# Expert down weights loaded from ScalarE's queue instead of SyncE's, in a two-layer streaming encoder

## The chip, the cores and the metric

One core of one Trainium2 chip runs the whole program. The metric is the device time of one execution in microseconds; every kernel is run several times and the median is quoted. Engines are called TensorE (PE), VectorE (DVE), ScalarE (ACT), GpSimd (POOL) and SyncE (SP). SyncE only issues transfers and waits. The transfers themselves are carried out by 16 DMA engines, fed through queues. SBUF is the on-chip memory of 128 partitions, PSUM the banks that TensorE writes.

## The reference

Two layers are computed for 512 prompt tokens and 64 sample tokens of width 1024, all in float32. Layer 0 has a mixer of pooling and sparse attention, layer 1 a gated mixer; behind each mixer stands a mixture of 32 experts, of which every token takes two inside one of four groups. Only the experts matter for this change:

```python
def expert_block(args):
    xb, e = args
    return (jax.nn.silu(xb @ w_gate[e]) * (xb @ w_up[e])) @ w_down[e]
```

`w_gate[e]` and `w_up[e]` are 1024 x 256, `w_down[e]` is 256 x 1024: three matrices of 1 MB (1024 KB) for each expert and layer. The results of a token's two experts are weighted by their gates and added to the token's row.

## The kernel before, in words

The program is written engine by engine. Each engine has its own list of instructions, in order, and engines meet only at semaphores: an instruction raises one when it is done, another engine waits until it has reached a number.

**The expert stage** (one for each layer, `experts(l)` on every engine). Each of the 32 experts has a block of 64 token slots; two experts are handled together as a *pair*, so there are 16 pairs, 0 to 15, and `overflow` pairs behind them for experts with more than 64 tokens. With these inputs there is one overflow pair in layer 1 and none in layer 0. For pair i, the engines do this:

- GpSimd gathers the pair's 128 rows from memory (`gather`, L567), by an indirect transfer in its own queue, two pairs ahead.
- TensorE transposes the rows of the next pair (`turned`, L1619), ScalarE copies the transposed rows out of PSUM.
- TensorE multiplies with the gate and up weights (`up`, L1599 to L1604, 32 matmuls) and raises `s_gud`. Before, it waits until all four loads of the pair's gate and up weights are counted on `s_wgu` (L1626).
- ScalarE applies Silu (L849), VectorE multiplies by the up half (L1203), TensorE transposes the hidden rows, VectorE copies them (L1207).
- TensorE multiplies with the down weights (`down`, L1611 to L1617, 16 matmuls) and raises `s_dd`. Before, it waits for the two down loads on `s_wd` (L1637).
- ScalarE and VectorE copy one half each of the output to SBUF (L855, L1211), and GpSimd scatters it to memory by another indirect transfer (`scatter`, L574).

TensorE's order is: gate and up of pair i, transposes of the rows of i+1, transposes of the hidden rows of i, down of i, then gate and up of i+1. On ScalarE, `rest(i, b, g)` (L845) does the Silu of pair i, the copies of the turned rows of i+1, and the copy of half of the output of i.

**Where the weights lie.** A pair needs 4 MB of gate and up weights and 2 MB of down weights. There are two buffers for a pair, `wgu[0]`/`wdn[0]` and `wgu[1]`/`wdn[1]`, in the array `ring`, and a third one that is used once in each layer, for pair 2 (`wgu[2]` in `dw`, `wdn[2]` in `hT`). Pairs 0, 1 and 2 are loaded before the stage begins. Pair 3 follows pair 0 in buffer 0, pair 4 follows pair 1 in buffer 1, pair 5 follows pair 3 in buffer 0, and from there on odd pairs use buffer 0 and even pairs buffer 1.

**Who issues the loads.** All of them are issued by SP, in the order in which `experts(l)` on SP writes them (L378 to L398). `gu(i, b, used)` waits until `s_gud` says that the gate and up matmuls of the buffer's last user are done and then issues four loads of 1 MB; `dn(i, b, used)` waits until `s_dd` says the same of its down matmuls and issues two. The order in SP's program, and so in its queue, is gate and up of 3, down of 3, gate and up of 4, down of 4, and so on to gate and up of 15, down of 15. Behind them SP issues, in layer 0, two dense weight loads of 2 MB for the next mixer (`dense(7)`, `dense(8)`, L399 to L401); in both layers it then takes care of overflow pairs, whose six loads go to buffer 1 once the down matmuls of pair 14 are done (L403 to L415), and of reloading the scattered rows for `combine` (L423). ScalarE issues no transfers before the change.

Of the kernel before, what the change touches and what calls it, by code (L numbers as in the profile page):

```python
# [36 lines left out]
PAIRS = NE * BLK // P  # L37
# [58 lines left out]
def build(nc, a, out):  # L96

    es = ExitStack()
    with es:
# [68 lines left out]
        wdn = [ring[:, 12288 * b + 8192:12288 * b + 12288].rearrange("p (e c n) -> p e c n", e=2, c=2) for b in range(2)]  # L168
# [115 lines left out]
        s_wd = [[sem(f"down_loaded{l}{b}") for b in range(3)] for l in L2]  # L284
# [4 lines left out]
        s_hte, s_dd, s_yea, s_yed = sem("hiddenT"), sem("down_done"), sem("y_by_act"), sem("y_by_dve")  # L289
# [42 lines left out]
        def _(sp):  # L332
            def dense(q):
                if q >= 2:
                    sp.wait_ge(s_dwf, q - 1)
                if q == 2:
                    src = a["par_w_in"][0, :, 0:PW_].rearrange("(p c) n -> p c n", c=C)
                elif q < 5:
                    lo = PW_ + order(q)
                    src = a["par_w_in"][0, :, lo:lo + QC].rearrange("(p c) n -> p c n", c=C)  # L340
                elif q < 7:
                    src = a["par_w_out"][0, :, (q - 5) * 512:(q - 4) * 512].rearrange("(c p) n -> p c n", c=C)
                elif q < 11:
                    lo = [1024, 1536, 0, 512][q - 7]
                    src = a["gm_w_in"][0, :, lo:lo + 512].rearrange("(p c) n -> p c n", c=C)
                else:
                    src = a["gm_w_out"][0, :, (q - 11) * 512:(q - 10) * 512].rearrange("(c p) n -> p c n", c=C)
                sp.dma_start(dw[:, q % 2, :, 0:src.shape[2]], src).then_inc(s_dw[q % 2], 16)
# [13 lines left out]
            def gate_ups(l, e0, dst, signal, ks=(0, 1)):  # L362
                for k in ks:
                    for i, w in enumerate(("moe_w_gate", "moe_w_up")):
                        sp.dma_start(dst[:, k, i], a[w][l, bass.ds(e0 + k, 1)]  # L365
                                     .rearrange("e (p c) n -> p (e c) n", c=C)).then_inc(signal, 16)

            def downs(l, e0, dst, signal):
                for k in range(2):
                    sp.dma_start(dst[:, k], a["moe_w_down"][l, bass.ds(e0 + k, 1)]  # L370
                                 .rearrange("e (p c) n -> p (e c) n", c=2)).then_inc(signal, 16)
# [6 lines left out]
            def experts(l):  # L378

                def gu(i, b, used):  # L380
                    sp.wait_ge(s_gud, used + PAIRS * l)
                    gate_ups(l, 2 * i, wgu[b], s_wgu[l][b])

                def dn(i, b, used):
                    sp.wait_ge(s_dd, used + PAIRS * l)
                    downs(l, 2 * i, wdn[b], s_wd[l][b])

                gu(3, 0, 1)
                dn(3, 0, 1)
                gu(4, 1, 2)  # L390
                dn(4, 1, 2)
                with sp.Fori(2, PAIRS // 2 - 1) as r:
                    gu(2 * r + 1, 0, 2 * r)
                    dn(2 * r + 1, 0, 2 * r)
                    gu(2 * r + 2, 1, 2 * r + 1)
                    dn(2 * r + 2, 1, 2 * r + 1)
                gu(PAIRS - 1, 0, PAIRS - 2)
                dn(PAIRS - 1, 0, PAIRS - 2)  # L398
                if l == 0:  # L399
                    for q in (7, 8):  # L400
                        dense(q)  # L401

                sp.wait_ge(s_ovf, l + 1)  # L403
                npairs = sp.value_load(ovf[0:1, NOV + 1:NOV + 2], min_val=0, max_val=NOV // 2)
                with sp.If(npairs > 0):
                    with sp.Fori(0, npairs) as m:
                        sp.wait_ge(o_d[l], m + 1)
                        es_ = [sp.value_load(ovf[0:1, bass.ds(2 * m + k, 1)], min_val=0, max_val=NE - 1) for k in range(2)]
                        for k, e in enumerate(es_):
                            for i, w in enumerate(("moe_w_gate", "moe_w_up")):  # L410
                                sp.dma_start(wgu[1][:, k, i], a[w][l, bass.ds(e, 1)]
                                             .rearrange("e (p c) n -> p (e c) n", c=C)).then_inc(o_wgu[l], 16)
                        for k, e in enumerate(es_):
                            sp.dma_start(wdn[1][:, k], a["moe_w_down"][l, bass.ds(e, 1)]
                                         .rearrange("e (p c) n -> p (e c) n", c=2)).then_inc(o_wd[l], 16)  # L415
                with sp.Else():
                    pass
# [59 lines left out]
            third_pair(0, 0)  # L477
            load_gain(2)
            experts(0)
            combine(0)  # L480

# [26 lines left out]
            downs(1, 2, wdn[1], s_wd[1][1])  # L508
            load_gain(4)
            experts(1)  # L510
            combine(1)
            for j in range(NT):
# [137 lines left out]
        def _(act):  # L650
            def copy(dst, src, scale=1.0):
                return act.activation(dst, src, ACT.Copy, scale=scale)  # L652
# [72 lines left out]
            for task in tasks:  # L725
                if task[0] == "proj":
                    proj_copy(task[1], task[2])
                elif task[0] == "pool":
                    m = task[1]
                    g, n = m // 2, UNIT[task]  # L730
# [7 lines left out]
                elif task[0] == "state":  # L738
                    n = UNIT[task]
# [3 lines left out]
                elif task[0] == "map":  # L743
                    g, n = task[1], UNIT[task]
# [10 lines left out]
                elif task[0] == "turn":  # L755
                    i = task[1]
# [15 lines left out]
                else:  # L772
                    u = task[1]
                    b = IDX_TILES[u // NIH]
# [57 lines left out]
            def experts(l):  # L832
                act.wait_ge(s_nrm4, l + 1)
                act.activation(gex[:, :, :], ls[:, :, 0:4], ACT.Exp)
                act.activation(gsm[:, :, 1:2], gdf[:, :, 0:1], ACT.Exp).then_inc(s_ge, 1)

                def turned(i, b, first=False):
                    act.wait_ge(s_xt, i + 1 + PAIRS * l)
                    if not first:
                        act.wait_ge(s_gud, i - 1 + PAIRS * l)  # L840
                    for k in range(2):
                        ins = copy(xT[:, b, 4 * k:4 * k + 4, :], ps[k][:, :].rearrange("p (c t) -> p c t", c=4))
                    ins.then_inc(s_xte, 1)

                def rest(i, b, g, first=False, last=False):  # L845
                    act.wait_ge(s_gud, i + 1 + PAIRS * l)
                    if not (first and b == 0):
                        act.wait_ge(s_hh, i + PAIRS * l)
                    act.activation(sg, ps[2 + b][:, 0:FE], ACT.Silu).then_inc(s_sg, 1)  # L849
                    if not (last and b == 1):  # L850
                        turned(i + 1, 1 - b, first and b == 0)
                    act.wait_ge(s_dd, i + 1 + PAIRS * l)
                    if not first:
                        act.wait_ge(s_sc[l][b], 16 * g)
                    copy(yb[:, b, 512:1024], ps[7][:, :]).then_inc(s_yea, 1)  # L855

                act.wait_ge(s_gat, l + 1)
                turned(0, 0, True)
                rest(0, 0, 0, True)
                rest(1, 1, 0, True)  # L860
                with act.Fori(1, PAIRS // 2 - 1) as r:
                    rest(2 * r, 0, r)
                    rest(2 * r + 1, 1, r)
                rest(PAIRS - 2, 0, PAIRS // 2 - 1)
                rest(PAIRS - 1, 1, PAIRS // 2 - 1, last=True)
                act.wait_ge(s_ovf, l + 1)
                npairs = act.value_load(ovf[0:1, NOV + 1:NOV + 2], min_val=0, max_val=NOV // 2)
                with act.If(npairs > 0):
                    with act.Fori(0, npairs) as m:
                        act.wait_ge(o_t[l], m + 1)  # L870
                        for k in range(2):
                            ins = copy(xT[:, 0, 4 * k:4 * k + 4, :], ps[k][:, :].rearrange("p (c t) -> p c t", c=4))
                        ins.then_inc(o_te[l], 1)
                        act.wait_ge(o_gu[l], m + 1)
                        act.activation(sg, ps[2][:, 0:FE], ACT.Silu).then_inc(o_sg[l], 1)
                        act.wait_ge(o_d[l], m + 2)
                        act.wait_ge(o_fr[l], m + 1)
                        copy(yb[:, 0, 512:1024], ps[7][:, :]).then_inc(o_y[l], 1)
                with act.Else():
                    pass  # L880

            experts(0)
            act.activation(eps[:, 2:3], eps[:, 0:1], ACT.Sqrt)
            split(7)
# [879 lines left out]
```

## Time and profile before

| what | value |
|---|---|
| median of 3 runs | 1137.75 us (1133.67 to 1138.25) |
| the profiled execution | 1137.98 us, of which the span that the profile covers is 1136.1 us |
| busy share of the span: TensorE, VectorE, ScalarE, GpSimd | 81%, 32%, 24%, 16% |
| mean granted TensorE clock | 0.916 of full speed |
| moved by all queues | 279.19 MB, mean 246 GB/s |
| moved by the hardware queue that SP issues to | 259.68 MB |
| expert stage of layer 0, first gate and up matmuls to last down matmuls | 343.6 to 587.5 us |
| expert stage of layer 1, the same with the overflow pair | 836.8 to 1099.7 us |

How to read it: the busy share of an engine is a mean over stages with different limits, so it does not say what a stage is worth. The chain of work that ended last is followed back from the last instruction, each step to what released it; the stretches give busy time, granted clock and transfer rate for a part of the span. A DMA issue on SP is the time in which the issue is made, and "to landing" is the time from there until the semaphore has been counted up by it. The engines that carry one transfer count separately, and two transfers that share a semaphore are counted together.

### The profile page before, as it was taken

To read this page: it belongs to the slowest core of one execution; us is meant where nothing else is said; L and a number is where in the kernel's file an instruction comes from. 1 tells how busy PE (TensorE), PEld (TensorE's weight loads), DVE (VectorE), ACT (ScalarE), POOL (GpSimd) and SP (SyncE) were. 2 spreads that over 40 slices of the span, in tenths; PEclk is the share of its full clock that TensorE was granted. 3 is DMA by queue.
4 is the path that set the end of the run, shared out by engine and by line. 5 is a ranking of instruction groups with operands and counts; after the bars stand their busy time and mean duration, and the time that the engine had idled before them with its cause. 6 is when DMAs were issued, how large, how long until landed. Compare 5 with 4: busy or idle time off the path is not lost.

```text
span 1136.1 us, 12504 instructions
## 1 busy us (share of the span) xinstructions
PE 925.9 (81%) x4500; PEld 517.2 (46%) x4500; DVE 361.4 (32%) x902; ACT 274.2 (24%) x580; POOL 184.5 (16%) x260
## 2 busy tenths in 40 slices
PE   6999989999929997778756999999569987778750
PEld 4566545455524433233225789978424433233220
DVE  3048994343360110011029164423421110010017
ACT  4132234455402111011024432312211111011012
POOL 0000710000011221110102433330012211110110
PEclk9999998999958999899886999999669999999895
DMA  8210133400378999999976322045669999999926
GB/s 263 89 59 1 59 124 128 169 19 19 145 294 324 370 419 422 421 421 418 420 255 193 107 61 100 25 201 204 250 230 415 375 421 421 421 421 419 387 111 230
DMA packets 65784, 279.19 MB, mean 246 GB/s; under 512 B 14813, under 2 KB 21853, under 8 KB 39242
## 3 DMA queue, kind: packets, MB, share of 16 engines
q1 hardware_dynamic: 55946, 259.68, 58.1%
q0 software_dynamic: 9792, 18.90, 4.5%
q8 instruction: 29, 0.48, 0.2%
q14 instruction: 17, 0.14, 0.0%
HBM read 269.28 MB, written 26.03 MB: 260 GB/s over the span
## 4 chain that ended last, share of the span: by engine, by line
PE 58%; DMA 23%; DVE 7%; ACT 4%; POOL 4%; issue 3%; SPq 1%; POOLq 0%; ACTq 0%; DVEq 0%
DMA ring<-in_moe_w_up 20%; PE bank L1602 16%; PE bank L1336 12%; PE bank L1325 8%; PE bank L1301 5%; PE bank L1707 5%; PE bank L1615 4%; PE bank L1384 3%; PE bank L1448 1%; PE bank L1496 1%; POOL mid L548 1%; DVE mid L951 1%; SPq L365 1%; PE bank L1463 1%; PE bank L1722 1%
## 5 line engine op out<-in xcount | busy, mean ns | idle before, releaser
L1602 PE MATMUL bank<-ring,mid 128*64 128x512 f32 x992 | 249.2, 660 | 57.5 <-DMA ring<-in_moe_w_up 53.6
L1602 PEld LDWEIGHTS bank<-ring,mid 128*64 128x64 f32 x992 | 84.0, 151 | 219.6 <-issue 207.7
L652 ACT ACTIVATE mid<-bank 128x512 f32<-128x512 f32 (+6 forms) x182 | 84.7, 508 | 265.1 <-PE bank L1615 124.1
L1301 PE MATMUL bank<-con,mid 128*128 128x128 f32 (+2 forms) x614 | 97.3, 299 | 48.5 <-DVE mid L951 32.7
L1615 PE MATMUL bank<-ring,mid 128*64 128x512 f32 x496 | 113.3, 597 | 18.6 <-issue 12.9
L1301 PEld LDWEIGHTS bank<-con,mid 128*128 128x128 f32 (+2 forms) x614 | 80.2, 186 | 94.8 <-issue 49.2
L1203 DVE TENSOR_TENSOR mid<-mid,bank 128x256 f32<-128x256 f32 x32 | 13.5, 421 | 312.3 <-ACT mid L849 312.3
L1336 PE MATMUL bank<-dw,hT 128*128 128x402 f32 (+1 forms) x384 | 105.4, 458 | 0.6 <-PE bank L1336 0.6
L849 ACT ACTIVATE mid<-bank 128x256 f32<-128x256 f32 x32 | 12.3, 385 | 287.4 <-PE bank L1602 287.4
L1336 PEld LDWEIGHTS bank<-dw,hT 128*128 128x128 f32 (+1 forms) x384 | 57.6, 177 | 41.4 <-issue 7.2
L1615 PEld LDWEIGHTS bank<-ring,mid 128*64 128x64 f32 x496 | 39.0, 136 | 71.6 <-issue 71.6
L1336 PE MATMUL bank<-dw,ring 128*128 128x512 f32 (+1 forms) x192 | 69.5, 533 | 0.3 <-PE bank L1336 0.3
L564 POOL COPY six<-tab 128x2 int32 (+1 forms) x32 | 5.7, 178 | 374.7 <-DVE mid L1211 374.7
L1211 DVE COPY mid<-bank 128x512 f32<-128x512 f32 x32 | 22.1, 691 | 122.8 <-PE bank L1615 122.8
L585 POOL TENSOR_TENSOR dw_low<-dw,dw_high 128x2048 fp32r<-128x2048 f32 x10 | 47.9, 4813 | 72.8 <-ACT dw_high L652 72.8
L652 ACT ACTIVATE ring<-bank 128x128 f32<-128x128 f32 (+5 forms) x76 | 30.5, 425 | 100.0 <-PE bank L1336 61.7
L564 POOL COPY gix<-tab 128x2 int32 (+1 forms) x34 | 7.5, 220 | 266.7 <-DVE tab L1179 259.7
L677 ACT ACTIVATE mid<-x 128x1024 f32<-128x1024 f32 (+1 forms) x25 | 26.4, 1056 | 60.7 <-DVE x L1236 29.2
L571 POOL DMA_INDIRECT mid<-h_rows,gix x34 | 35.8, 1054 | 18.0 <-issue 18.0
L1336 PEld LDWEIGHTS bank<-dw,ring 128*128 128x128 f32 (+1 forms) x192 | 26.6, 172 | 25.4 <-issue 21.2
L578 POOL DMA_INDIRECT y_rows<-mid,six x32 | 32.2, 1007 | 17.4 <-issue 17.4
L1325 PE MATMUL bank<-dw_high,hT_high 128*128 128x512 f32 (+1 forms) x80 | 32.2, 403 | 2.1 <-POOL dw_low L585 1.7
(203 smaller groups left out, 1167.4 us busy)
## 6 DMA issues: line engine op xcount, KB each, us to landing
ring<-in_moe_w_gate SPq DMA_DIRECT2D x62, 1024.0 KB, 12.2
ring<-in_moe_w_up SPq DMA_DIRECT2D x62, 1024.0 KB, 15.6
ring<-in_moe_w_down SPq DMA_DIRECT2D x62, 1024.0 KB, 17.9
dw<-in_gm_w_in SPq DMA_DIRECT2D x4, 2048.0 KB, 19.8
ring<-y_rows SPq DMA_DIRECT2D x8, 1024.0 KB, 7.8
dw<-in_par_w_in SPq DMA_DIRECT2D x4, 1608.0 KB, 9.1
dw<-in_par_w_out SPq DMA_DIRECT2D x2, 2048.0 KB, 8.4
hT<-in_moe_w_down SPq DMA_DIRECT2D x4, 1024.0 KB, 13.5
```

Source lines behind the costliest of these rows:

```text
L571: pool.indirect_dma_start(xg[:, b, :], None, h_rows[l], bass.IndirectOffsetOnAxis(ap=gix[:, b, 0:1], axis=0), bounds_check=T - 1, oob_is_e ...
L578: pool.indirect_dma_start(y_rows[l], bass.IndirectOffsetOnAxis(ap=six[:, b, 1:2], axis=0), yb[:, b, :], None, bounds_check=2 * T - 1, oob_ ...
L585: pool.tensor_tensor(dwl[:, q % 2, 4 * k:4 * k + 4, :], part, high[q - 7][:, 4 * k:4 * k + 4, :].bitcast(F32), ALU.subtract).then_inc(s_lo, 1)
L652: return act.activation(dst, src, ACT.Copy, scale=scale)
L677: act.activation(junk[0:ROWS[j], :], x[0:ROWS[j], j, :], ACT.Square, scale=D ** -0.5, accum_out=st[0:ROWS[j], j:j + 1]).then_inc(s_ssq, 1)
L1301: return pe.transpose(dst, src, ident[0:k, 0:k])
L1325: ins = pe.matmul(acc, left[:, c, cols], right[:, c, :], start=(c == 0 and n == 0), stop=(c == C - 1 and n == 2))
L1336: ins = pe.matmul(acc, left(c), cols, start=(c == 0), stop=(c == C - 1))
L1384: ins = pe.matmul(unit_bank(n)[:, 0:HALF], dw[:, 0, c, g * P:(g + 1) * P], hT[:, c, (m % 2) * HALF:(m % 2 + 1) * HALF], start=(c == 0), st ...
L1602: ins = pe.matmul(ps[2 + b][64 * k:64 * k + 64, :].rearrange("p (w n) -> p w n", w=2), xT[:, b, c, 64 * k:64 * k + 64], w[:, k, :, c, :], ...
L1615: ins = pe.matmul(ps[6 + hf][64 * k:64 * k + 64, :], hhT[:, b, c, 64 * k:64 * k + 64], w[:, k, c, hf * 512:hf * 512 + 512], start=(c == 0) ...
L1707: ins = pe.matmul(ps[u_bank(n) + k][:, 0:HALF], w[:, c, cols], rows[:, c, k * HALF:(k + 1) * HALF], start=(c == 0 and i == 0), stop=(c == ...
```

## The change

The issue of the down loads of pairs 3 to 15 is taken out of SP's program. ScalarE's `rest` gets an argument `to=(i, b)`: with it, ScalarE issues the two down loads of pair i into buffer b once it has copied its half of the output of the pair that it is at. ScalarE waits for `s_dd` of that pair ahead of that copy already (L852), and this is the pair that used the buffer last, so no wait is added. The down loads of pairs 0 to 2 and of the overflow pair, and all gate and up loads, stay with SP. Pairs 2 and 3 stand outside ScalarE's loop now, because pair 2 issues nothing.

```diff
@@ SP, experts(l)
-                def dn(i, b, used):
-                    sp.wait_ge(s_dd, used + PAIRS * l)
-                    downs(l, 2 * i, wdn[b], s_wd[l][b])
-
                 gu(3, 0, 1)
-                dn(3, 0, 1)
                 gu(4, 1, 2)
-                dn(4, 1, 2)
                 with sp.Fori(2, PAIRS // 2 - 1) as r:
                     gu(2 * r + 1, 0, 2 * r)
-                    dn(2 * r + 1, 0, 2 * r)
                     gu(2 * r + 2, 1, 2 * r + 1)
-                    dn(2 * r + 2, 1, 2 * r + 1)
                 gu(PAIRS - 1, 0, PAIRS - 2)
-                dn(PAIRS - 1, 0, PAIRS - 2)
@@ ScalarE, experts(l)
-                def rest(i, b, g, first=False, last=False):
+                def next_downs(i, b):
+                    for k in range(2):
+                        act.dma_start(wdn[b][:, k], a["moe_w_down"][l, bass.ds(2 * i + k, 1)]
+                                      .rearrange("e (p c) n -> p (e c) n", c=2)).then_inc(s_wd[l][b], 16)
+
+                def rest(i, b, g, first=False, last=False, to=None):
...
                     copy(yb[:, b, 512:1024], ps[7][:, :]).then_inc(s_yea, 1)
+                    if to is not None:
+                        next_downs(*to)
...
-                rest(0, 0, 0, True)
-                rest(1, 1, 0, True)
-                with act.Fori(1, PAIRS // 2 - 1) as r:
-                    rest(2 * r, 0, r)
-                    rest(2 * r + 1, 1, r)
+                rest(0, 0, 0, True, to=(3, 0))
+                rest(1, 1, 0, True, to=(4, 1))
+                rest(2, 0, 1)
+                rest(3, 1, 1, to=(5, 0))
+                with act.Fori(2, PAIRS // 2 - 1) as r:
+                    rest(2 * r, 0, r, to=(2 * r + 2, 1))
+                    rest(2 * r + 1, 1, r, to=(2 * r + 3, 0))
                 rest(PAIRS - 2, 0, PAIRS // 2 - 1)
```

## Rows read from the trace of the kernel before

**Rows 1.** The page: busy time of TensorE, and the chain's shares by line

```profile
PE 925.9 (81%) x4500; PEld 517.2 (46%) x4500; DVE 361.4 (32%) x902; ACT 274.2 (24%) x580; POOL 184.5 (16%) x260
PE 58%; DMA 23%; DVE 7%; ACT 4%; POOL 4%; issue 3%; SPq 1%; POOLq 0%; ACTq 0%; DVEq 0%
```

**Rows 2.** The chain in order of time (start us, us, what), both expert stages

```profile
417.42 22.76 DMA ring<-in_moe_w_up
...
552.91 21.80 DMA ring<-in_moe_w_up
574.76 7.11 PE bank L1602 x32
...
589.36 3.25 DMA y_rows<-mid,six
...
1046.30 22.52 DMA ring<-in_moe_w_up
1068.86 10.10 PE bank L1602 x32
...
1101.72 2.65 DMA y_rows<-mid,six
```

**Rows 3.** Stretches: busy PE, PEld, DVE, ACT, POOL; PEclk, DMA share, GB/s

```profile
380.00:390.00 10.00, 9.99 (x48) 3.99 (x48) 0.69 (x1) 0.72 (x2) 2.79 (x6) 1.00 0.88 354
400.00:570.00 170.00, 137.59 (x606) 54.33 (x601) 16.21 (x32) 21.99 (x43) 28.99 (x61) 0.92 1.01 420
420.00:430.00 10.00, 8.46 (x40) 2.61 (x36) 0.69 (x1) 0.62 (x2) 2.80 (x6) 1.00 1.02 426
900.00:1060.00 160.00, 131.16 (x577) 52.01 (x574) 14.71 (x29) 19.59 (x38) 27.89 (x60) 0.94 1.02 421
```

**Rows 4.** Down loads of pair 15, issue ns and landing: layer 0, then layer 1

```profile
L370 SPq DMA_DIRECT2D ring<-in_moe_w_down x2: 328/380/433, 557.2 to 557.6; - x2
...
DMA to landing us min/median/max: 13.3/17.7/22.0
...
L370 SPq DMA_DIRECT2D ring<-in_moe_w_down x2: 327/380/433, 1050.6 to 1051.0; - x2
...
DMA to landing us min/median/max: 15.9/19.7/23.4
```

**Rows 5.** Timeline: two down issues, the output copy, gate and up matmuls of pair 5

```profile
454.66 0.81 SPq L370 DMA_DIRECT2D ring<-in_moe_w_down  x2
454.66 0.60 ACT L652 ACTIVATE mid<-bank 128x512 f32<-128x512 f32 x1 [3.47 <-PE bank L1615]
408.59 7.07 PE L1602 MATMUL bank<-ring,mid 128*64 128x512 f32 x32
```

**Rows 6.** Waits of SP's program: us in total, times, longest us

```profile
SPq L365 <- PE bank L1602: 252.6, 26, 18.6
```

**Rows 7.** Last up load of the overflow pair, layer 1: issue ns and landing

```profile
L411 SPq DMA_DIRECT2D ring<-in_moe_w_up x1: 928/928/928, 1068.1 to 1068.1; - x1
...
DMA to landing us min/median/max: 16.2/16.2/16.2
```

**Rows 8.** Landing: 8 gathers at 430 to 570 us, then 14 down loads at 430 to 550 us

```profile
DMA to landing us min/median/max: 9.0/9.9/10.2
...
DMA to landing us min/median/max: 13.5/22.2/27.2
```

**Rows 9.** Timeline: gate and up matmuls of the overflow pair, idle before and its releaser

```profile
1086.94 7.09 PE L1602 MATMUL bank<-ring,mid 128*64 128x512 f32 x32 [1.25 <-ACT mid L652]
```

**Rows 10.** Third of the four gate and up loads of pair 15: layer 0, layer 1

```profile
L365 SPq DMA_DIRECT2D ring<-in_moe_w_gate x1: 432/432/432, 552.4 to 552.4; - x1
...
DMA to landing us min/median/max: 13.3/13.3/13.3
...
L365 SPq DMA_DIRECT2D ring<-in_moe_w_gate x1: 431/431/431, 1045.8 to 1045.8; - x1
...
DMA to landing us min/median/max: 16.0/16.0/16.0
```

## The prediction

> **What bounds the kernel now.** I read the page first, then the chain in order of time, then busy time by stretch, then single instructions and landings. The page gives TensorE 81% of the span and the chain 58% of it, with 23% of the chain in DMA, nearly all of that (20%) under the gate and up loads [rows 1]. So the average says TensorE; the chain says that some stage is held by weight loads. The chain in order of time shows which one: in both expert stages it runs through the last up load of a pair, with 22 us from issue to landing, straight into the matmuls that read it [rows 2]. The stretches agree. From 400 to 570 us and from 900 to 1060 us the DMA share is 1.01 and 1.02 at 420 and 421 GB/s, while TensorE is busy for 138 of 170 us and 131 of 160 us; only before, at 380 to 390 us, is there a hole (0.88) [rows 3]. In these two stretches the transfers set the pace, whoever issues them. What the reader should keep from this: bytes per pair and layer are the same after the change, and so is the moment at which the saturated stretch begins, since pair 5's gate and up loads (the first after the hole) are still released by pair 3's matmuls. The end of a layer is therefore set by one question: **which bytes have to be through before the gate and up weights of the last pair, 15, are complete.**
>
> Today one queue holds, in this order: gate and up of 14, down of 14, gate and up of 15, down of 15. The last item is not needed first, it travels while pair 15's gate and up matmuls run (7.11 us in layer 0, 10.10 us in layer 1 [rows 2]). Landing of gate and up of 15: 552.91 + 21.80 = 574.7 us, and 1046.30 + 22.52 = 1068.8 us [rows 2]. Landing of down of 15: 557.6 + 22.0 = 579.6 us, and 1051.0 + 23.4 = 1074.4 us [rows 4]. The differences, 4.9 and 5.6 us, are what two expert down matrices (2.1 MB, at 421 GB/s 5.0 us) cost at the full rate, and today they lie under the matmuls.
>
> **The change, part by part.**
>
> Removed from SP: per layer, 13 pairs of down issues (pairs 3 to 15), each 0.81 us for two [rows 5], and 13 waits for the down matmuls. SP is no bottleneck: it waits 252.6 us for the gate and up matmuls before it issues their successors [rows 6]. None of its down waits holds back a later gate and up load, as the down matmuls of pair i-1 end before the gate and up matmuls of pair i do, in TensorE's order. I cost this part at 0. At the end of layer 0 SP now issues the two dense weight loads right behind the gate and up loads of pair 15; they stand behind these in the same queue and can't delay them. 0.
>
> Added to ScalarE: the same 52 issues over both layers, behind the PSUM copy of the pair's output. By SP's rows two cost 0.81 us, and at worst 2 x 0.93 us [rows 5, 7]. Queued behind them on ScalarE is the Silu of the next pair, which waits for that pair's matmuls. Where TensorE is the bound, these take 7.07 us from the end of the down matmuls [rows 5], and the copy before the issues takes 0.60 us [rows 5], so 6.4 us of cover are there for 0.8 to 1.9 us. In the saturated stretch TensorE waits for loads on top of that, and the cover is larger. The scatter is released by the copy, ahead of the issues. Cost 0; were the cover gone, 26 x 0.81 = 21 us. The issue itself comes up to 1 us later than on SP, while the weights are needed a pair and a half later: 0.
>
> Moved: the down loads go into a second queue, and this is what counts. A down load of pair i+2 is issued when the down matmuls of pair i end. Today it then stands behind up to 15 us of gate and up loads. In a queue of its own it would be served beside them. The trace has a case of that: gathers go through GpSimd's queue, and while SP's queue is saturated they land 9.9 us after their issue in the median, against 22.2 us for the down loads in SP's queue in the same stretch [rows 8]. So a second queue does not wait for the first one's backlog. The Trainium skill ("DMA: Bandwidth & Descriptors", section "Queues, rings and completion order") says the same as a rule: each DMA engine goes round the queues that have work, a packet at a time. By that rule two full queues get half each, and the trace's overtaking gathers agree; a rule of strict issue order would give no change at all (second rival).
>
> With half the rate, 2.1 MB take 10 us. Down of 15 is issued at 557.2 us now [rows 4], 17.5 us before gate and up of 15 are complete; less 1 us for ScalarE's later issue that leaves 16.5 us (both ends move by the shift), so it is all through before they are. The same holds for every pair from 6 on: each gate and up load ends one down load later than now, once and not cumulatively, because the period is set by the bytes: from pair 7's landing at 417.42 + 22.76 = 440.2 us to pair 15's it is 134.5 us, 16.8 us a pair [rows 2]. Layer 0: **+4.9 us**; layer 1: **+5.6 us**. Between the bounds, 0 (the down load gets no share before the end) and the whole down load (nothing else is there to be let past), I take the whole one, since 16.5 us stand against 10 us needed.
>
> Behind the landing: in layer 0 the tail is matmuls, scatter and reload of rows, all of which move along. The last scatter takes 3.25 us in layer 0, beside dense loads, and 2.65 us in layer 1 without [rows 2]; the dense loads end where they did, so the shifted scatter meets less of them: **-0.6 us**. In layer 1 one overflow pair follows. Its matmuls start on ScalarE's copy, not on a load [rows 9]; its up load landed at 1068.1 + 16.2 = 1084.3 us [rows 7], and its start would move from 1086.9 to 1092.5 us. Its loads are released by the down matmuls of pair 14 and come up to 5.6 us later, but the queue still has bytes then (until 1074.4 us), so they land near 1084 us, at worst 1090 us. Hidden, 0.
>
> TensorE's clock: pair 15's gate and up matmuls took 7.11 us in layer 0 and 10.10 us in layer 1 [rows 2], and the mean granted clock of the two stretches is 0.92 and 0.94 of full speed [rows 3], so that it stands at its lower level, 1.2 GHz, now and then. Nothing in the change decides which it is: 0, with 3.0 us either way.
>
> Sum: 4.9 - 0.6 + 5.6 = +9.9 us. The profiled execution took 1137.98 us (span 1136.1 us and 1.9 us around it), 0.2 us over the median of the three runs, 1137.75. So 1137.98 + 9.9 = 1147.9 us. About 0.5% (5.7 us) is what a measurement of this kernel can tell from no change.
>
> **The rivals.**
>
> Second, no effect: transfers are served by time of issue whatever queue they are in, or the new queue gets little beside a full one. Then down of 15 ends after gate and up of 15 as now: 1138 us. For it: both of these queues are of the hardware kind, and no row shows two such at once. Against: the gathers.
>
> Third, the other side: two queues feed the 16 DMA engines better than one. In favour: the engines don't keep step now. The third of the four gate and up loads of pair 15 was counted complete at 552.4 + 13.3 = 565.7 us and the fourth at 574.7 us, 9.0 us apart where 1 MB needs 2.5 us: the slowest engine lags by 6.5 us. In layer 1 it is 1045.8 + 16.0 = 1061.8 against 1068.8 us, a lag of 4.5 us [rows 10]. If the second queue closed this, 11.0 us come back: 1136.9 us. If also the rate rose from 420 to the 426 GB/s of the best 10 us [rows 3], 1.4% of the two stretches' 330 us is another 4.7 us: 1132.2 us. It ends below the old time by what can be told only from 15.6 us of gain on (9.9 + 5.7), 4.7% of the 330 us. Against: a share of 1.01 leaves no idle time to fill, and GpSimd's queue is a second one already. The Trainium skill (same page, "Issuing engines are not separate DMA queues") also rules out a bandwidth gain: the queues end at the same engines; the shares of 1.01 agree.
>
> Fourth, worse: with the down loads gone early, less is queued when gate and up of pair i land, by sizes about 14 us instead of 20 us of transfers. The next load comes when the matmuls end, 7.1 to 10.1 us later. That suffices for the slowest engine, but those ahead by 6.5 us are near empty. If all engines lost 1 us a pair by it, over 2 x 10 pairs that is 20 us on top: 1168 us; half of that, 1158 us.
>
> **How the numbers follow.** Forecast 0.52: 1142 to 1154 us (9.9 us, 3 us of clock either way, and a partial share downwards). Of it 0.05 lies within 0.5%. No effect 0.15, all within. Third 0.20: half within 0.5%, half beyond it. Fourth 0.13, all slower. Faster 0.10; same 0.05 + 0.15 + 0.10 = 0.30; slower 0.47 + 0.13 = 0.60. The range goes from 1134 us (leaves out some 0.10 of the third) to 1156 us (leaves out most of the fourth). The likeliest case's own range is 1142 to 1154 us.
>
> **What would show it.** The page has a second hardware queue. Down loads land some 10 to 12 us after issue instead of 22 us; the last up load of a pair from 6 on lands later after its issue for one pair, and then the period of about 17 us is unchanged. In the chain the matmuls of pair 15 start near 579.7 and 1074.4 us instead of 574.8 and 1068.9 us; DMA share stays at 1.00 or more until then. Wrong would be: those starts unmoved or earlier (second or third), a period over 18 us or a share below 0.97 in the stretch (fourth), or a Silu on ScalarE that starts late behind its DMA issues, which I cost at nothing.

## The result, and the profile after

The changed kernel takes 1147.71 us (median of 6 runs, 1146.52 to 1149.04), the kernel before 1138.0 us in the same comparison. The ratio is **1.0092, 95% interval 1.0072 to 1.0111**: slower by 0.9%. A ratio is worked out from all executions of the two kernels, so it need not be the quotient of the two medians. Forecast were 1147.9 us, a ratio of 1.0087 to the profiled execution.

The page of the changed kernel: the hardware queues (packets, MB, share), and the weight loads by issuing engine with KB and median us to landing. Its span is 1145.9 us, 9.8 us more than before.

```profile
q1 hardware_dynamic: 48458, 205.15, 46.4%
q10 hardware_dynamic: 7488, 54.53, 11.4%
...
ring<-in_moe_w_gate SPq DMA_DIRECT2D x62, 1024.0 KB, 10.2
ring<-in_moe_w_up SPq DMA_DIRECT2D x62, 1024.0 KB, 14.8
ring<-in_moe_w_down ACTq DMA_DIRECT2D x52, 1024.0 KB, 12.8
```

A second hardware queue, q10, carries 54.53 MB, the 52 down loads of 1 MB. From their issue to their landing it is 12.8 us in the median of all 52. For the 14 that are issued from 430 to 550 us it is 12.6 us, where 14 in SP's queue took 22.2 us in the same stretch [rows 8]. For pair 15 in layer 0:

```profile
L838 ACTq DMA_DIRECT2D ring<-in_moe_w_down x2: 339/339/339, 562.1 to 562.6; - x2
...
DMA to landing us min/median/max: 11.1/12.8/14.5
```

Its down loads have landed at 562.6 + 14.5 = 577.1 us, 2.0 us before its gate and up loads (579.1 us, in the chain below), which were issued 4 to 6 us ahead of them. They overtake. Before, they landed 4.9 us behind.

The chain in order of time (start us, us, what), the parts that answer to [rows 2], with the start of either stage:

```profile
342.60 9.15 PE bank L1602 x32
...
418.94 26.16 DMA ring<-in_moe_w_up
...
557.95 21.12 DMA ring<-in_moe_w_up
579.12 8.68 PE bank L1602 x32
...
595.29 3.24 DMA y_rows<-mid,six
...
842.70 9.97 PE bank L1602 x32
...
1056.59 22.24 DMA ring<-in_moe_w_up
1078.87 9.68 PE bank L1602 x32
1096.53 7.11 PE bank L1602 x32
...
1111.31 2.64 DMA y_rows<-mid,six
```

Read it stage by stage. The stages began at 343.55 and 836.76 us before; at 342.60 and 842.70 us now. From the start of a stage to pair 15's gate and up matmuls it was 231.2 us and is 236.5 us in layer 0, **+5.3 us**; in layer 1 it was 232.1 us and is 236.2 us, **+4.1 us**. The rest adds up to little: layer 0 started 0.95 us earlier, pair 15's matmuls in layer 0 took 8.68 us for 7.11 us (+1.6), the way from pair 15's matmuls to those of the overflow pair in layer 1 took 17.66 us for 18.08 us (-0.4), and the tail 0.2 us more. -0.95 + 5.3 + 1.6 + 4.1 - 0.4 + 0.2 = 9.8 us, the whole difference of the spans.

The lateness comes once and does not grow. Pair 7's last up load landed at 418.94 + 26.16 = 445.1 us, 4.9 us later than before (5.9 us if counted from the start of the stage), and from there to pair 15's (557.95 + 21.12 = 579.1 us) it is 134.0 us, where it was 134.5 us. The period of 16.8 us a pair stayed, as the bytes did.

Stretches of the changed kernel (columns as in [rows 3]):

```profile
400.00:570.00 170.00, 137.08 (x590) 54.30 (x586) 15.35 (x30) 20.66 (x40) 28.11 (x61) 0.91 1.01 411
900.00:1060.00 160.00, 128.97 (x563) 51.39 (x559) 14.67 (x29) 20.06 (x39) 26.12 (x55) 0.90 1.01 417
```

The share is 1.01 as before, but the rate fell from 420 and 421 to 411 and 417 GB/s. That is a rival explanation: two hardware queues in use at once might move less, and the loss might be that. And there is a third: what ScalarE has to do in addition. Its timeline:

```profile
443.21 0.60 ACT L643 ACTIVATE mid<-bank 128x512 f32<-128x512 f32 x1 [3.65 <-PE bank L1615]
443.36 0.84 ACTq L838 DMA_DIRECT2D ring<-in_moe_w_down  x2
454.16 0.38 ACT L845 ACTIVATE mid<-bank 128x256 f32<-128x256 f32 x1 [10.35 <-PE bank L1602]
```

Two issues take 0.84 us, and the Silu behind them (L845) starts 10 us later, released by TensorE. That speaks against the third, but only the runs below decide.

One more row shows the sharing of the DMA engines. GpSimd's gathers, 8 of them at 430 to 570 us, landed in 9.9 us in the median [rows 8]; in the changed kernel it is:

```profile
DMA to landing us min/median/max: 12.3/13.1/13.9
```

### The profile page after: what moved, and what is told of

Its sections match the earlier page's. It is cut to its first block, busy times and chain, and to the rows that moved or that the text cites. A ratio compares the mean times of both kernels' runs of the same rounds, so it can differ in the third digit from the quotient of the medians.

```text
span 1145.9 us, 12536 instructions
## 1 busy us (share of the span) xinstructions
PE 929.8 (81%) x4500; PEld 518.6 (45%) x4500; DVE 361.5 (32%) x902; ACT 274.0 (24%) x580; POOL 184.6 (16%) x260
## 3 DMA queue, kind: packets, MB, share of 16 engines
q10 hardware_dynamic: 7488, 54.53, 11.4%
## 4 chain that ended last, share of the span: by engine, by line
PE 57%; DMA 25%; DVE 7%; ACT 4%; POOL 4%; issue 2%; SPq 1%; POOLq 0%; ACTq 0%; DVEq 0%
DMA ring<-in_moe_w_up 22%; PE bank L1602 15%; PE bank L1336 11%; PE bank L1325 8%; PE bank L1301 5%; PE bank L1707 5%; PE bank L1615 4%; PE bank L1384 3%; PE bank L1448 2%; SPq L365 1%; PE bank L1496 1%; POOL mid L539 1%; DVE mid L951 1%; PE bank L1463 1%; PE bank L1722 1%
## 5 line engine op out<-in xcount | busy, mean ns | idle before, releaser
L1602 PE MATMUL bank<-ring,mid 128*64 128x512 f32 x992 | 253.8, 670 | 63.5 <-DMA ring<-in_moe_w_up 59.6
L1615 PE MATMUL bank<-ring,mid 128*64 128x512 f32 x496 | 113.3, 597 | 18.6 <-issue 11.7
L1203 DVE TENSOR_TENSOR mid<-mid,bank 128x256 f32<-128x256 f32 x32 | 13.5, 421 | 322.7 <-ACT mid L845 322.7
L845 ACT ACTIVATE mid<-bank 128x256 f32<-128x256 f32 x32 | 12.3, 384 | 298.1 <-PE bank L1602 298.1
## 6 DMA issues: line engine op xcount, KB each, us to landing
ring<-in_moe_w_down ACTq DMA_DIRECT2D x52, 1024.0 KB, 12.8
```

Source lines behind the costliest of these rows:

```text
L1602: ins = pe.matmul(ps[2 + b][64 * k:64 * k + 64, :].rearrange("p (w n) -> p w n", w=2), xT[:, b, c, 64 * k:64 * k + 64], w[:, k, :, c, :], ...
L1615: ins = pe.matmul(ps[6 + hf][64 * k:64 * k + 64, :], hhT[:, b, c, 64 * k:64 * k + 64], w[:, k, c, hf * 512:hf * 512 + 512], start=(c == 0) ...
```

## The experiments

Three theories. **Order:** only what gets through ahead of the last pair's gate and up loads costs, because everything behind them lies under the last matmuls. **Contention:** two hardware queues move less. **ScalarE:** its issues hold up the pair. All diffs are against the kernel named.

**1. Pair 15's down loads back on SP.** Against the changed kernel:

```diff
                 gu(PAIRS - 1, 0, PAIRS - 2)
+                sp.wait_ge(s_dd, PAIRS - 2 + PAIRS * l)
+                downs(l, 2 * (PAIRS - 1), wdn[0], s_wd[l][0])
@@ ScalarE
-                with act.Fori(2, PAIRS // 2 - 1) as r:
+                with act.Fori(2, PAIRS // 2 - 2) as r:
...
+                rest(PAIRS - 4, 0, PAIRS // 2 - 2, to=(PAIRS - 2, 1))
+                rest(PAIRS - 3, 1, PAIRS // 2 - 2)
```

> The changed kernel, with the down loads of pair 15 alone back in SyncE's program, behind pair 15's gate and up loads (ScalarE keeps those of pairs 3 to 14). Order theory (only what overtakes the last pair's gate and up loads costs): nothing overtakes at the end, so the whole loss goes: 1138 us, ratio 0.998 to 1.002 to the kernel before; pair 15's gate and up matmuls start near 575 and 1069 us again, though pairs 6 to 14 still start about 5 us later than in the kernel before. Contention theory (two hardware queues in use at once move less, 411 against 420 GB/s in layer 0): 24 of 26 pairs of loads are as in the changed kernel, so nearly all of the loss stays: 1146 to 1148 us. ScalarE theory (its issues hold up Silu and copies): 24 of 26 stay, 1146 to 1148 us.

Measured: 1141.06 us (12 runs) beside 1139.35 us, ratio 1.0025, interval 1.0007 to 1.0043. Of the 0.92% some 0.67 points are gone with 4 of the 52 loads. The order theory gets most of it, not all. The timeline of TensorE in this run says where the rest is (start us, us, then in brackets the idle time before and its releaser; gate and up matmuls are L1606 here, down L1619):

```profile
566.35 7.09 PE L1606 MATMUL bank<-ring,mid 128*64 128x512 f32 x32 [1.56 <-DMA ring<-in_moe_w_up]
573.37 1.51 PE L1305 MATMUL bank<-con,mid 128*128 128x128 f32 x10
575.54 3.65 PE L1619 MATMUL bank<-ring,mid 128*64 128x512 f32 x16 [0.65 <-issue]
579.50 7.09 PE L1606 MATMUL bank<-ring,mid 128*64 128x512 f32 x32 [0.30 <-PE bank L1619]
```

Pair 15's matmuls (579.50) are no longer released by a load, but by TensorE's own down matmuls. Pair 14's loads were still overtaken by pair 14's down loads, so pair 14 started late, and 13.15 us of work lie between the two starts, where the loads used to be 15.6 us apart (559.15 to 574.76 us). So only 2.5 us can be caught up there: counted from the start of the stage (344.47 us here), pair 14 is 6.3 us late and pair 15 still 3.8 us. My expectation had overlooked that TensorE becomes the next bound. The trace shows what pair 15 waits for, not the size of the 0.25%: this execution took 1145.25 us, 4.2 us over the median.

**2. Only pair 15's down loads on ScalarE.** Against the kernel before:

```diff
-                dn(PAIRS - 1, 0, PAIRS - 2)
@@ ScalarE
-                with act.Fori(1, PAIRS // 2 - 1) as r:
+                with act.Fori(1, PAIRS // 2 - 2) as r:
...
+                rest(PAIRS - 4, 0, PAIRS // 2 - 2)
+                rest(PAIRS - 3, 1, PAIRS // 2 - 2, to=(PAIRS - 1, 0))
```

> The kernel before, with the down loads of pair 15 alone issued by ScalarE in its own queue (one pair of loads in each layer). Order theory: they overtake pair 15's gate and up loads, about 16 us are there for some 10 us of shared transfer, so the whole loss is here: 1147 us, ratio 1.007 to 1.010; pair 15's matmuls start about 5 us later in either layer, pairs 6 to 14 where they were. Contention theory and ScalarE theory: 2 of 26 pairs of loads, so under 1 us: 1138 to 1139 us.

Measured: 1151.14 us beside 1139.35 us, ratio 1.0116 (1.0091 to 1.0142). Four loads of 52 make the whole loss and a little more. TensorE's timeline:

```profile
560.28 7.09 PE L1610 MATMUL bank<-ring,mid 128*64 128x512 f32 x32 [1.52 <-DMA ring<-in_moe_w_up]
...
581.84 8.90 PE L1610 MATMUL bank<-ring,mid 128*64 128x512 f32 x32 [8.72 <-DMA ring<-in_moe_w_up]
...
1061.74 7.09 PE L1610 MATMUL bank<-ring,mid 128*64 128x512 f32 x32 [1.56 <-DMA ring<-in_moe_w_up]
...
1083.98 8.71 PE L1610 MATMUL bank<-ring,mid 128*64 128x512 f32 x32 [9.32 <-DMA ring<-in_moe_w_up]
```

From pair 14's start to pair 15's it is 21.6 us in layer 0 and 22.2 us in layer 1; before it was 15.6 and 16.7 us. The lateness at the last pair is 6.0 and 5.5 us. In layer 0 two more things come on top. Pair 15's 32 matmuls take 8.90 us at a granted clock of 0.79, for 7.09 us at 1.00 before. And pair 14 was already 2.2 us late, counted from the start of the stage (342.47 us here): 217.8 us for 215.6 us. Nothing had overtaken by then, and run 6, with one queue, shows the like, so it is not put down to the second queue; where it comes from is open.

**3. The roles swapped.** Against the kernel before: SP's `gu(...)` lines go, ScalarE issues them between its copies of the turned rows and its wait for the down matmuls.

```diff
                     if not (last and b == 1):
                         turned(i + 1, 1 - b, first and b == 0)
+                    if to is not None:
+                        next_gate_ups(*to)
                     act.wait_ge(s_dd, i + 1 + PAIRS * l)
@@ SP
                 if l == 0:
+                    sp.wait_ge(s_wgu[0][0], 64 * (PAIRS // 2))
                     for q in (7, 8):
```

> The roles swapped: ScalarE issues the four gate and up loads of pairs 3 to 15 (behind its copies of the turned rows), SyncE keeps the down loads; the dense loads behind pair 15 wait until pair 15's gate and up loads have landed, so that they can't overtake. Order theory: the down loads overtake as in the changed kernel, so 1146 to 1149 us. ScalarE theory: ScalarE issues twice as many loads as in the changed kernel (four for two), so twice its loss: 1155 us or more. If the loss came from the down loads' later issue on ScalarE it would be gone: 1138 us.

Measured: 1150.02 us beside 1139.35 us, ratio 1.0111 (1.0089 to 1.0132). Near the changed kernel's time (1.0092), not twice its loss: the number of ScalarE's issues doubled and mattered little, if at all.

**4. All six loads of a pair on ScalarE.** As run 3, and the down loads with `next_downs(*to)` behind the copy as in the changed kernel; SP issues none for pairs 3 to 15.

> All six loads of pairs 3 to 15 issued by ScalarE, in one queue, gate and up of a pair ahead of its down; dense loads as in the run before (they wait until pair 15's gate and up loads have landed). Order theory: one queue, the old order, so the old time: 1138 us, at most 1.5 us more as gate and up loads are issued some 2 us later at the first load behind the hole in the transfers. ScalarE theory: three times the issues of the changed kernel, 1155 us or more. Contention theory: one hardware queue again, 1138 us.

Measured: 1137.49 us (12 runs) beside 1139.35 us, ratio 0.9996 (0.9978 to 1.0014). Three times the issues of the changed kernel on ScalarE, one queue, the old order: the old time. The ScalarE theory is out, and so is any idea that ScalarE's queue is worse than SP's.

**5. The down loads of pairs 14 and 15 back on SP.** As run 1, with `dn(PAIRS - 2, 1, PAIRS - 3)` between the gate and up loads of pairs 14 and 15; ScalarE keeps pairs 3 to 13.

> As the run with pair 15's down loads back on SyncE, which kept 0.25%, but with those of pair 14 back as well (ScalarE keeps pairs 3 to 13, 22 of 26). Order theory, with what that run's timeline adds: there pair 14's gate and up matmuls started late, and pair 15's then waited for TensorE itself (13.1 us of matmuls between the two starts) and not for a load; with pair 14 in the old order this is gone too: 1138 to 1139 us, ratio 0.998 to 1.0015, and pair 15's matmuls are released by a load again. Contention theory (what was left is the price of two hardware queues at once): 22 of 26 pairs of loads are unchanged, so the 0.25% stays: 1142 us.

Measured: 1136.18 us (12 runs) beside 1137.32 us, ratio 0.9985 (0.9962 to 1.0007). 44 of 52 loads still go through the second queue, and nothing of the loss is left. The trace shows how: pair 13 still starts late (546.05 us, 3.9 us later than before counted from the start of the stage), but pair 14's loads are there in time, its matmuls start at 558.59 us without any wait, and pair 15's are released by a load again. A stretch of this run, to be read against that of the changed kernel:

```profile
400.00:570.00 170.00, 136.58 (x612) 55.57 (x610) 16.23 (x32) 22.13 (x43) 28.10 (x61) 0.92 1.01 414
```

The rate is low here as well, 414 GB/s, and the time is the old one. So the lower rate in a stretch is no measure of the loss. The contention theory is out, and the 0.25% that run 1 kept went with pair 14's lateness.

**6. The dose without a second queue.** Against the kernel before:

```diff
+                if l == 0:
+                    dense(7)
                 gu(PAIRS - 1, 0, PAIRS - 2)
                 dn(PAIRS - 1, 0, PAIRS - 2)
                 if l == 0:
-                    for q in (7, 8):
-                        dense(q)
+                    dense(8)
```

> The kernel before, one queue, with the first dense weight load of the next mixer (2 MB, one of two behind pair 15 in layer 0) issued ahead of pair 15's gate and up loads instead of behind them. A dose of the same cost without any second queue. Order theory: the same number of bytes as one pair's down loads stands ahead of the last gate and up loads, in one layer: +5.0 us (2.1 MB at 421 GB/s), 1143 to 1145 us, ratio 1.003 to 1.006. Contention theory and ScalarE theory: one queue and nothing on ScalarE, 1138 us.

Measured: 1148.38 us beside 1137.32 us, ratio 1.0096 (1.0062 to 1.013). In kind the order theory is confirmed, since nothing but the order of one queue was touched; in size I was off by twice. TensorE's timeline of layer 0:

```profile
561.89 7.09 PE L1603 MATMUL bank<-ring,mid 128*64 128x512 f32 x32 [1.67 <-DMA ring<-in_moe_w_up]
...
583.20 8.90 PE L1603 MATMUL bank<-ring,mid 128*64 128x512 f32 x32 [8.47 <-DMA ring<-in_moe_w_up]
```

Pair 14 to pair 15: 21.3 us for 15.6 us, so the dose itself is 5.7 us (5.0 expected). Another 1.8 us is the clock (8.90 us for 7.09 us), as in run 2. And 2.7 us were there at pair 14 already (561.89 for 559.15 us), ahead of the dense load's effect; this execution was that late from pair 7 on (442.75 for 440.40 us). In layer 1, where the edit changes nothing, 3.0 us came back. The profiled execution, 1145.40 us, is the fastest of the six and 7.4 us over that of the kernel before; the median is another 3.0 us higher. So 5.7 us of dose and 1.8 us of clock are shown; why the ratio says some 11 us is open.

**7. Pair 15 by expert.** Can the last pair be made to end sooner by the same logic? Against the kernel before: the second expert's two loads get a semaphore of their own, and the matmuls do one expert, wait, then the other.

```diff
+                    if split:
+                        up(b, wgu[w], (0,))
+                        pe.wait_ge(s_wl[l], 32)
+                        up(b, wgu[w], (1,)).then_inc(s_gud, 1)
...
```

> The kernel before, with the gate and up matmuls of pair 15 done one expert after the other, each half waiting only for its own two loads (a semaphore of its own for the second half). Order theory: what counts is what must be through before the last pair's matmuls can end; the first half's 16 matmuls (3.5 us of 7.1) run while the second half's 2.1 MB (5.0 us) land, so 3.5 us in each layer are gained: 1131 to 1133 us, ratio 0.993 to 0.996. If TensorE's lower clock takes it back, down to 1 us in a layer: 1136 us. Contention theory says nothing of it: 1138 us.

Measured: 1140.78 us beside 1137.32 us, ratio 1.0027 (1.0006 to 1.0049). A miss. TensorE's timeline of layer 0, and two of its weight loads:

```profile
572.89 12.26 PE L1605 MATMUL bank<-ring,mid 128*64 128x512 f32 x32 [0.30 <-PE bank L1618]
...
573.78 0.14 PEld L1605 LDWEIGHTS bank<-ring,mid 128*64 128x64 f32 x1 [0.29 <-issue]
574.21 0.14 PEld L1605 LDWEIGHTS bank<-ring,mid 128*64 128x64 f32 x1 [0.29 <-issue]
```

The start came 1.9 us earlier, but the 32 matmuls took 12.26 us for 7.09 us, at a granted clock of 1.00 in both. The weight loads show why: one every 0.43 us. In the kernel before, in the same place, it is two every 0.43 us:

```profile
575.67 0.14 PEld L1602 LDWEIGHTS bank<-ring,mid 128*64 128x64 f32 x2 [0.29 <-issue]
576.10 0.14 PEld L1602 LDWEIGHTS bank<-ring,mid 128*64 128x64 f32 x2 [0.29 <-issue]
```

The two experts use two column halves (128*64), and by these rows matmuls on different halves run side by side only if they follow each other in turn. My edit had put all of one half first.

**8. Pair 15 by input rows.** The repair: the matmuls keep their order, and the loads are cut so that the first four hold rows c = 0 to 3 of all matrices, the last four c = 4 to 7. Against the kernel before:

```diff
-                gu(PAIRS - 1, 0, PAIRS - 2)
+                for h, signal in enumerate((s_wgu[l][0], s_wl[l])):
...
+                            sp.dma_start(wgu[0][:, k, i, 4 * h:4 * h + 4], src[:, 4 * h:4 * h + 4, :]).then_inc(signal, 16)
@@ TensorE
+                        up(b, wgu[w], range(4))
+                        pe.wait_ge(s_wl[l], 64)
+                        up(b, wgu[w], range(4, C)).then_inc(s_gud, 1)
```

> The kernel before, with pair 15's gate and up loads cut by input rows instead of by expert: eight loads of 0.5 MB, the first four on the old semaphore, the last four on a new one; the matmuls keep their order, with a wait in their middle, so that the two experts' matmuls stay paired on TensorE's two column halves. Order theory: the second half of the matmuls (3.5 us at the full clock) is what is left after the last landing, if TensorE is free early enough. It stood idle before pair 15's matmuls for 1.07 us in layer 0 and 3.77 us in layer 1, so that the gain is 1.1 us and 3.5 us, 4.6 us in all: 1132.5 to 1134 us, ratio 0.994 to 0.998. If loads in pieces of 4 KB a partition run slower, or the clock takes it back: 1.000.

Measured: 1138.53 us beside 1139.66 us, ratio 1.0007 (0.9989 to 1.0024): nothing. The chain of layer 0 and TensorE's timeline of layer 1 show both gains made and given back:

```profile
572.12 7.10 PE bank L1608 x32
...
586.71 5.70 DMA y_rows<-mid,six
592.47 4.74 DMA ring<-y_rows
```

```profile
1065.76 7.09 PE L1608 MATMUL bank<-ring,mid 128*64 128x512 f32 x32 [0.34 <-PE bank L1621]
...
1083.22 9.88 PE L1608 MATMUL bank<-ring,mid 128*64 128x512 f32 x32 [3.63 <-DMA ring<-in_moe_w_up]
```

In layer 0 the last scatter starts 2.65 us earlier (586.71 for 589.36 us) and lands when it did (592.41 for 592.61 us): it takes 5.70 us for 3.25 us. The second dense load lands at 592.2 us here, so that nearly the whole scatter runs beside it. In layer 1 pair 15 starts 3.1 us earlier and the overflow pair, which used to be released by ScalarE [rows 9], now waits 3.63 us for its own loads, and then runs at 9.88 us for 7.09 us.

**9. Runs 5 and 8 together.**

> The same cut of pair 15's loads, in the kernel whose down loads of pairs 3 to 13 come from ScalarE and those of 14 and 15 from SyncE (ratio 0.9985 to the kernel before, its idle time before pair 15's matmuls 1.27 and 2.44 us). Order theory: 1.3 and 2.4 us on top, 3.7 us in all, ratio 0.993 to 0.998. If that kernel's 0.15% was chance, the same as the run before or up to 1 us more.

Measured: 1137.56 us beside 1139.66 us, ratio 0.9993 (0.9976 to 1.001). No gain either; in layer 1 the overflow pair waits 2.98 us for its loads here. No version tried is faster than the kernel before by more than its interval.

## Why the prediction was right

**The mechanism** is as it was put: the stage is bound by transfers, a second queue is served beside the first, and only the bytes ahead of the last pair's gate and up loads count. Runs 1 and 2 place the loss at the last pair, run 5 clears the other 44 loads, runs 3 and 4 clear ScalarE, and run 6 makes the loss in one queue. The rule of the Trainium skill ("DMA: Bandwidth & Descriptors", "Queues, rings and completion order"), that a DMA engine goes round its queues packet by packet, agrees: the median of 12.6 us for a down load is near the 10 us that half the rate would give, and not the 22.2 us of a load behind SP's backlog. The gathers show the sharing without any estimate. In the expert stages of the six kernels that use one hardware queue there, they land in 9.6 to 10.0 us in the median (run 2, which uses the second one for pair 15 alone, counts with them); in the five that use two (the changed kernel and runs 1, 3, 5 and 9) it is 13.1 to 13.5 us, in either layer.

The step "it is all through before they are" held, but narrowly. Counted on were 16.5 us for a transfer of 10 us; pair 15's down loads were through 2.0 us before its gate and up loads in layer 0, and 2.3 us in layer 1.

**Layer 0, +4.9 us:** measured 5.3 us. **Layer 1, +5.6 us:** mis-sized, measured 4.1 us. The lateness stands at 4.3 us from pair 9 on and hardly changes up to pair 15. One execution of each kernel can't tell the rest: with one queue and the old order, layer 1 takes 232.1 us (before), 232.7 us (run 4) and 230.4 us (run 6) from its start to pair 15, a spread of 2.3 us, more than the 1.5 us that are missing.

**A slip in the signs.** The sum adds both layers, but the expected start of pair 15 in layer 1, 1074.4 us, leaves out what layer 0 has shifted, and so does the overflow pair's 1092.5 us. With +4.3 us of layer 0 in front, the prediction's own terms give 1068.9 + 4.3 + 5.6 = 1078.8 us; measured 1078.87 us.

**The scatter, -0.6 us:** failed. It took 3.24 us in layer 0, as before. Two premises were wrong. The dense loads did not end where they did: the second landed at 591.8 us before and at 590.3 us now. So the scatter at 595.29 us met none of them at all, and still took 3.24 us. So no run shows that the 3.25 us at 589.36 us were the dense loads' doing, though that scatter met 2.4 us of them; in run 8, where nearly the whole scatter runs beside the second dense load, it took 5.70 us. Layer 1's scatter takes 2.64 us in the changed kernel too; why it is shorter no run tells.

**The clock, 0 with 3 us either way:** +1.6 us in layer 0 and -0.4 us in layer 1, inside the allowance. What decides it is not shown. Behind more than 8 us of idle time pair 15's matmuls took 8.7 to 8.9 us in runs 2 and 6, but pairs 7 to 13 of layer 0 in the changed kernel took 8.8 us behind 2.2 to 3.2 us.

**Costed at nothing, and nothing:** SP's saved issues, ScalarE's 52 issues (run 4 bears three times as many) and the later issue of the down loads. The overflow pair stayed hidden: its matmuls moved from 1086.94 to 1096.53 us with pair 15.

**The rivals.** "No effect" is refuted by the overtaking. "Better fed engines" did not come: the rate did not rise. "Emptier queues" has something in it, as the rate fell to 411 GB/s, but the period stayed at 16.8 us and in run 5 a rate of 414 GB/s goes with the old time.

That forecast and time agree within 0.2 us is partly luck. Forecast were 10.5 us for the two load terms and -0.6 us for the scatter, 9.9 us. Measured were 9.4 us for the load terms, and what filled the gap was not forecast: 1.6 us of clock, against which stand 0.95 us of an earlier start and 0.4 us in layer 1. Run 2, with the same step at the last pair, came out 0.24 points higher.

## What to carry to other kernels

In a stage bound by transfers, list what must have landed before the last piece of work can start; a transfer that is needed later and is moved to a queue of its own, or ahead in the same queue, costs about its full time at the end of every such stage, however little the rest changes (here 4.1 to 6.0 us for 2.1 MB, which are 5.0 us at the full rate). Put such a transfer behind the last urgent one; in the middle of the stage its queue hardly matters. Before you expect a gain from an earlier last start, price the three things that come next: the engine's own earlier work, the transfers that it will meet, and the loads of whatever follows.

## What the runs showed of the hardware that was not expected

- Matmuls on two column halves overlap only when they alternate: 32 of them in 7.09 us in turn, in 12.26 us one half after the other (run 7).
- With a second hardware queue in use the gathers in GpSimd's queue landed in 13.1 to 13.5 us for 9.6 to 10.0 us, which cost no time (run 5 has the old time).
- With a second hardware queue the rate of the saturated stretches was lower at about the same share: 408 to 414 GB/s in layer 0 and 413 to 417 GB/s in layer 1 in the five kernels that use two, for 411 to 420 GB/s and 419 to 421 GB/s in the six others. The period of 16.8 us did not grow. In layer 0 the two groups touch: the 411 GB/s with one queue is run 6.
- The issue of a load can itself be held for long when much is queued. In the kernel before, SP stood for 16.5 us in the second of the two dense loads:

```profile
558.76 16.52 SPq L348 DMA_DIRECT2D dw<-in_gm_w_in  x1
```

There SP had nothing else to do. On an engine that computes, such an issue would hold up its work; ScalarE's two issues in the timeline above took 0.84 us.
